# Two visits of local attention moved behind the projection work that followed them

## The diff under test

In each turn of the loop over `j`, `half_piece(1)` is issued ahead of `weigh(j - 1, 2)` instead of behind it, and `half_piece(7)` ahead of `weigh(j, 1)`. Behind `weigh(j - 1, 2)` now comes `swap`, and behind `weigh(j, 1)` comes `turn_probs(j, 2)`. The other engines' programs are unchanged.

```diff
                 half_piece(0)
+                half_piece(1)
                 if j:
                     weigh(j - 1, 2)
-                half_piece(1)
                 pe.wait_ge(g_free[j % 2], U_IN + (B_SWA + 2 + j) // 2 + 1)
                 if j:
                     pe.wait_ge(probs_kept, j * 4 - 1)
...
                 half_piece(6)
+                half_piece(7)
                 weigh(j, 1)
-                half_piece(7)
                 turn_probs(j, 2)
```

## What the kernel has to compute

```python
z = jnp.einsum('btd,de->bte', x, w_in)            # all projections
...
logits = jnp.einsum('bnqgrd,bnkgd->bngrqk', qb, kb) * (SWA_HD ** -0.5)
probs = sink_softmax(logits, mask[None, :, None, None], sink)
o = jnp.einsum('bngrqk,bnkgd->bnqgrd', probs, vb)
...
h = layer_norm(ALPHA * x + mixed @ w_out, ln_mix_g, ln_mix_b)
```

## The kernel as it stood

| What | Value |
|---|---|
| Median of 3 runs | 2664.63 us (2664.04 to 2666.56) |
| The profiled execution's own time | 2663.82 us |
| Its span in the profile | 2662.2 us |
| TensorE matmuls busy | 2568.8 us (96%) |
| VectorE busy | 1489.3 us (56%) |
| ScalarE busy | 874.3 us (33%) |
| GpSimd busy | 324.5 us (12%) |
| TensorE in 697 to 720 us, inside the loop | 22.50 us busy of 23.00 us, granted clock 1.00 |

### One profiled run, no edit

One profiled execution on the slowest core, in us unless ns is written; L12 is line 12 of the kernel. 1 busy time (PEld: TensorE's weight loads), 2 busy tenths in 40 slices (PEclk: granted clock), 3 DMA queues, 4 the chain that ended last, 5 costly groups with the idle time before them and its releaser, 6 DMA issues.

```text
span 2662.2 us, 48268 instructions
## 1 busy us (share of the span) xinstructions
PE 2568.8 (96%) x18833; PEld 2478.8 (93%) x18833; DVE 1489.3 (56%) x2146; ACT 874.3 (33%) x1437; POOL 324.5 (12%) x325
## 2 busy tenths in 40 slices
PE   5999999999999997999999999999999999999995
PEld 5989898998788897999999999999999999999995
DVE  6334344344665445856666666666666544444446
ACT  4222223233443223443334343433434222222222
POOL 5102030212442166000000000000000000000000
PEclk9999999999999998999999999999999999999997
DMA  5323242422212222523333333333333533333332
GB/s 154 95 77 116 73 124 66 128 82 80 60 54 65 76 75 89 173 73 113 105 113 104 113 104 104 113 104 113 104 113 135 166 101 119 100 101 109 92 112 79
DMA packets 326889, 271.58 MB, mean 102 GB/s; under 512 B 11856, under 2 KB 311328, under 8 KB 325296
## 3 DMA queue, kind: packets, MB, share of 16 engines
q1 hardware_dynamic: 310288, 208.70, 25.7%
q0 software_dynamic: 15760, 55.76, 6.1%
q10 hardware_dynamic: 688, 4.85, 0.5%
HBM read 236.69 MB, written 33.03 MB: 101 GB/s over the span
## 4 chain that ended last, share of the span: by engine, by line
PE 91%; DVE 5%; ACT 2%; issue 1%; POOL 0%; DMA 0%; DVEq 0%; ACTq 0%
PE G L688 21%; PE G L676 19%; PE G L1102 17%; PE A L1102 17%; PE G L702 7%; PE G L1069 2%; PE A L1069 2%; PE A L808 1%; ACT lg L1296 1%; PE A L766 1%; PE A L762 1%; PE A L795 1%; POOL xl L2172 0%; DVE small L1601 0%; DVE yo L2159 0%
## 5 line engine op out<-in xcount | busy, mean ns | idle before, releaser
L688 PE MATMUL G<-fh,wh_d 128*128 128x288 f32 x1408 | 415.7, 295 | 0.0
L688 PE MATMUL G<-fl,wh_d 128*128 128x288 f32 x1408 | 415.5, 295 | 0.0
L688 PE MATMUL G<-fh,wl_d 128*128 128x288 f32 x1408 | 413.2, 293 | 0.0
L1580 DVE TENSOR_TENSOR wl<-raw,wh 128x512 fp32r<-128x512 f32 x200 | 163.8, 822 | 421.0 <-ACT wh L1157 420.7
L676 PE MATMUL G<-xh,wh 128*128 128x288 f32 (+1 forms) x1344 | 304.9, 308 | 6.1 <-issue 4.6
L1157 ACT CAST wh<-raw 128x512 fp32r<-128x512 f32 x232 | 143.2, 619 | 460.5 <-PE G L676 330.2
L676 PE MATMUL G<-xl,wh 128*128 128x288 f32 (+1 forms) x1344 | 290.9, 298 | 0.0
L676 PE MATMUL G<-xh,wl 128*128 128x288 f32 (+1 forms) x1344 | 290.1, 297 | 0.0
L1957 DVE TENSOR_TENSOR ul<-unit_raw,uh 128x1024 fp32r<-128x1024 f32 x160 | 195.5, 1223 | 145.8 <-ACT uh L1443 145.8
L2108 DVE TENSOR_TENSOR yb<-yb,G 128x576 f32 (+1 forms) x160 | 120.7, 754 | 261.1 <-PE G L688 261.1
L688 PEld LDWEIGHTS G<-fl,wh_d 128*128 128x128 f32 x1408 | 265.6, 189 | 0.0
(11 more groups left out here) (302 smaller groups left out, 5842.4 us busy)
## 6 DMA issues: line engine op xcount, KB each, us to landing
raw_d<-in_w_ffn_down SPq DMA_DIRECT2D x176, 256.0 KB, 2.7
raw<-in_w_in SPq DMA_DIRECT2D x168, 256.0 KB, 2.9
unit_raw<-in_w_ffn_gate SPq DMA_DIRECT2D x40, 1024.0 KB, 7.6
unit_raw<-in_w_ffn_up SPq DMA_DIRECT2D x40, 1024.0 KB, 7.6
raw<-in_w_out SPq DMA_DIRECT2D x64, 256.0 KB, 2.7
f_dram<-cu POOLq DMA_DIRECT2D x22, 576.0 KB, 3.2
f_raw<-f_dram POOLq DMA_DIRECT2D x11, 1152.0 KB, 6.1
states<-in_state_ret POOLq DMA_DIRECT2D x32, 256.0 KB, 4.6
```

What stands on the lines that cost most here:

```text
L688: mm = pe.matmul(G[:, q % 2, n, 0:NL], w[:, q, k, :], x[gs][:, k, n * NL:(n + 1) * NL], start=one, stop=(k == KP - 1 and w is wl_d))
L1580: dve.tensor_tensor(to[:, q], of[:, q], f32(high[:, q]), ALU.subtract).then_inc(piece_lo, 1)
```

## A guess before measuring

TensorE was taken to bound the loop over head pairs; 7 x (0.83 - 0.35) - 0.1 for pair 0 = 3.3 us more, giving 2667.9 us, range 2664.5 to 2672.5.

## Measured

The kernel needs nearly the same time, 0.14% more.

The changed kernel takes 2668.05 us (median of 22 runs, 2665.86 to 2671.36); the kernel before takes 2664.24 us (22 runs, 2662.04 to 2667.44). The ratio is 1.0014, with a 95% interval of 1.0008 to 1.0021: 3.8 us slower, small but clear of the noise.

A forecast was written before the change was run, and what follows sets the result against it.

The forecast's parts named there:

- TensorE bounds this stretch: Loop over head pairs: TensorE busy 22.50 of 23.00 us, so lengthening or shortening its work moves the end by as much.
- 0.83 us stand bare in seven pairs: At `swap` behind `weigh(j-1,2)`: TensorE continues about 1.42 us after `weigh` began, own work 0.59; pair 0 exempt.
- The joins save 0.35 us in a pair: Both joined visits: about 0.1 us each for one return to the projection fewer, plus 0.15 from a hidden wait.
- the hidden wait for the copied probabilities: Half piece between `turn_probs` and `weigh(j-1,2)`: 1.91 us against 1.70, mostly this wait; a second half piece hides it, saving 0.15.
- The other join brings no new wait: Join of `weigh(j, 1)` and `turn_probs(j, 2)`: the copies of probabilities come in time, so no wait is added.
- The way to the other side: At both joins: costlier returns, `mh`/`ml` round trip partly covered by loading swap's weights; 0.6 us saved per join, about 2661 us.

## Looking back

### Why the prediction was right

The forecast was 2667.9 us, as a sum of 0.83 us of new wait less 0.35 us saved in each of seven pairs; measured was 2668.05 us, against 2664.24 us before.

The main cause of the slowdown is one wait. With the projection moved ahead of it, `weigh(j-1,2)` (probabilities times values) is followed at once by `swap` (for the rotary embedding), which writes the same PSUM bank and must wait until ScalarE has copied it to `mh` and VectorE has formed `ml` from it. `swap` idles 0.86 us for that in six pairs and 1.08 us in the last, 6.2 us in all, where it idled 0.3 us before. With `swap` moved to two other banks, and both pairs of visits still in a row, the kernel took 2661.92 us against 2664.68 us for the kernel before; the same banks in the order of before made no difference (2664.70 us).

Step by step, where a join is two visits in a row with no projection between them, a half piece is 12 matmuls of the projection, and a turn is the time from one `swap` to the next:

- *TensorE bounds this stretch, so what it loses there moves the end.* Right. Of the 3.8 us at the end, 3.44 us stand between the first and the last `swap` of the loop.
- *0.83 us stand bare in seven pairs: `weigh`, `mh` and `ml` take 1.37 us, `swap` can start at 1.42, and `weigh` itself takes 0.59.* The mechanism is right, the size nearly. The chain took 1.37 us again; that both engines had been idle before it did not shorten it. But `swap` started 0.15 us behind its end, where the forecast put 0.05 without a row for it. It started 1.52 us behind `weigh`, and 0.60 us behind it with other banks: 0.92 us bare in this place. The transposes behind `swap` then came 2.85 us after it and not 2.94, which gives 0.09 us back, and between these two kernels a turn differs by 23.70 - 22.87 = 0.83 us. That this is the forecast's figure to the hundredth is luck.
- *The joins save 0.35 us in a pair.* About right. With the wait gone, a turn fell by 0.30 us (23.17 to 22.87). The join in front of the transposes gave 0.05 us and not 0.1, as the return to the projection then came 0.41 us after the transposes' start and not 0.35. The join in front of `swap`, with the hidden wait for the copied probabilities, gave 0.28 us (4.20 to 3.92 from `half_piece(0)` to `swap`), where 0.25 was forecast. The transposes behind `swap` took 0.03 us of it back (2.91 to 2.94 us after `swap`): they wait for the queries that VectorE rotates from what `swap` left, a gate that the prediction did not mention.
- *The other join brings no new wait.* This holds only beside the first join. Alone it added 0.14 us to a turn, because ScalarE's copy of the probabilities came 0.26 us later behind the delayed `mh`. With both joins the second half piece hides this. The step looked at whether the copies come in time and left out that the join moves the copies too.
- *The way to the other side, savings of 0.6 us for each join, or a round trip covered by swap's weight loads.* Neither: the joins saved 0.05 and 0.28 us, and the weight load of `swap` began 0.03 us ahead of its matmul, at 718.69, after `ml` had ended at 718.57, so it covered nothing.

In sum the forecast had 0.83 - 0.35 = 0.48 us more in a turn, and the runs showed 0.53 us.

One rule bears on the main cause. The Trainium skill, "Perfetto Trace Analysis", section "Matmuls", says that independent groups of matmuls should rotate through different PSUM banks, so that the other engines empty one bank while the next group runs. The runs agree: the same order of work lost 3.8 us with the shared bank and won 2.8 us without it.

Another bears on why the join in front of the transposes saved so little. The Trainium skill, "TensorEngine Tiling (Array Packing)", section "Key Properties", says that a change of tiling mode drains TensorE. By that rule a join of `weigh` (tiles of 128 x 64) and transposes (128 x 128, as the projection) keeps both changes of mode and moves only one of them. The trace agrees as far as it goes: the weight load of the transposes behind `weigh` came 0.17 us late, where behind the projection it had no idle time noted.

### What to carry to other kernels

Work that stands between two visits of the engine that bounds the kernel may be what covers a chain through other engines. Before taking it away, look for the buffer that the two visits share, and add up the chain from the first visit's start to the release of that buffer; what is longer than the first visit's own time will stand bare, and here 0.15 us more passed from the end of the chain to the second visit. Then look what the step behind the second visit waits for: here the transposes came 2.85 to 2.94 us after `swap` in each of these orders. If a join is wanted, give the second visit a buffer of its own first: here that turned 3.8 us lost into 2.8 us won.

Two moves that each cost something alone may cost less together: here the one hid the late copy that the other caused. Small moves are best read from the distance between two like instructions in the timeline, which repeated here to a few hundredths of a microsecond, while medians of the same kernel moved by 0.4 us between sets of runs.

### What the runs showed of the hardware

In four of the six traces read here TensorE's granted clock fell to 0.50, which is 1.2 GHz of 2.4, for about 3 us, behind an idle time of 2.11 us at the very first `swap`, ahead of the loop. All six have this idle time, and two stayed at 1.00. The same instruction in the kernel after and in the kernel before, which run the same program up to there:

```profile
630.86 2.31 PE L858 MATMUL A<-z_raw,perm 128*128 128x296 f32 x4 [2.11 <-DVE ml L1709]
```

```profile
630.74 1.24 PE L858 MATMUL A<-z_raw,perm 128*128 128x296 f32 x4 [2.11 <-DVE ml L1709]
```

and the windows of these executions there, after and then before (stretch, its length, busy time and instructions of TensorE, its weight loads, VectorE, ScalarE and GpSimd, then the granted clock, the DMA share and GB/s):

```profile
632.00:633.00 1.00, 1.00 (x4) 0.69 (x3) 0.00 (x0) 0.00 (x0) 0.61 (x1) 0.50 0.14 38
```

```profile
632.00:633.00 1.00, 1.00 (x9) 1.00 (x8) 0.96 (x2) 0.00 (x0) 0.50 (x1) 1.00 0.19 45
```

The four matmuls of this `swap` took 2.31 us and not 1.24, and the transposes after the next pieces came 5.78 us behind it instead of 4.21: 1.57 us lost in one execution and not in the other, after the same idle time. In the four traces with the fall this distance is 5.78 to 5.85 us, in the two without it 4.21 and 4.25. Behind the loop all six have an idle time of 2.64 or 2.65 us; there only the kernel before had a fall, with a mean clock of 0.88 in 836 to 850 us. One such fall costs over a third of the effect measured here, so the starts of single instructions in two traces may not be compared across them; the distances within the loop, where the clock was 1.00 in all six, may. What decides whether the clock falls at one such idle time wasn't tried.

The scatter of the times goes with the clock. Of the 33 executions of the kernel before beside the experiments, the four with a mean granted clock of 0.991 took 2662.16 to 2662.47 us and the four with 0.988 took 2667.62 to 2669.28 us. At 0.991 the kernel with the join in front of `swap` alone took 2665.64 to 2666.72 us (five executions), on average 3.8 us more than the kernel before at that clock, where the medians gave 2.6 us and the loop in the traces 3.82 us. The kernel with both joins and other banks took 2659.81 and 2660.33 us at that clock, 2.3 us less than the kernel before.
